# Convolution tables of the last chunk on GpSimd, ScalarE's dealt four to a chunk

**Profile.** How to read it: one execution, slowest core, us unless ns; L and a number is a source line. 1 busy time by engine, 2 the same in 40 slices (tenths; PEclk the granted TensorE clock), 3 DMA queues, 4 the chain that set the end, 5 groups by cost and what they waited for, 6 DMA issues and landing times.

```text
span 273.8 us, 4615 instructions; the slowest of 8 cores (271.0 to 273.8 us)
## 1 busy us (share of the span) xinstructions
PE 250.6 (92%) x1759; PEld 137.9 (50%) x1786; DVE 176.1 (64%) x288; ACT 152.3 (56%) x271; POOL 54.4 (20%) x105
## 2 busy tenths in 40 slices
PE   4478998798999999999999899999999999999991
PEld 1366448655644454444566554544544554554440
DVE  1642244365499999999985654355665657457883
ACT  2464348859822098753299925835624561562374
POOL 0335623354500000006100002101211120131331
PEclk9999999999999999999999999999999999999998
DMA  6999999400599967546698019341344642455435
GB/s 142 299 336 326 352 307 342 156 1 4 108 134 149 198 161 158 84 116 126 135 166 169 0 25 230 130 156 60 117 132 153 231 153 79 169 215 161 167 153 230
DMA packets 23336, 44.70 MB, mean 163 GB/s; under 512 B 9681, under 2 KB 13521, under 8 KB 23186
## 3 DMA queue, kind: packets, MB, share of 16 engines
q1 hardware_dynamic: 21538, 39.23, 47.3%
q0 software_dynamic: 1488, 4.85, 11.8%
q10 hardware_dynamic: 288, 0.33, 0.3%
HBM read 38.32 MB, written 10.93 MB: 180 GB/s over the span
## 4 chain that ended last, share of the span: by engine, by line
PE 82%; ACT 5%; DMA 5%; issue 2%; DVE 2%; POOL 1%; SPq 1%; ACTq 0%
PE PS L50 82%; DMA XA<-xp 5%; DVE HG L50 2%; ACT HG L50 2%; ACT HT L50 1%; POOL STAT L50 1%; SPq L50 1%; ACT U L50 0%; ACT TH L50 0%; ACT WT L50 0%; ACT XF L50 0%; DVE XR L50 0%; ACT SGP L50 0%; ACT HTH L50 0%; ACT JUNKB L50 0%
## 5 line engine op out<-in xcount | busy, mean ns | idle before, releaser
L50 PE MATMUL PS<-HT,WIN 128*128 128x512 bf16 (+1 forms) x813 | 145.6, 332 | 4.2 <-ACT HT L50 1.8
L50 PEld LDWEIGHTS PS<-HT,WIN 128*128 128x128 bf16 x832 | 70.8, 99 | 67.9 <-ACT HT L50 2.6
L50 ACT ACTIVATE JUNKB<-XR 128x1024 bf16<-128x1024 f32 (+1 forms) x20 | 17.7, 886 | 46.6 <-DVE XR L50 46.6
L50 ACT ACTIVATE WT<-WTAB,PP 128x384 bf16<-128x384 f32 x64 | 33.9, 605 | 4.7 <-DMA WTAB<-wtab 4.7
L50 DVE TENSOR_TENSOR XR<-PS,XR 128x512 f32<-128x512 f32 x32 | 22.0, 688 | 20.5 <-PE PS L50 20.4
L50 PE MATMUL PS<-WOUT,MIXC 128*128 128x512 bf16 x125 | 32.5, 379 | 0.2
L50 PE MATMUL PS<-WOUT,PL 128*128 128x512 bf16 x124 | 32.3, 379 | 0.2
L50 POOL TENSOR_SCALAR STAT<-STAT 128x1 f32<-128x1 f32 (+1 forms) x33 | 10.2, 310 | 105.6 <-ACT JUNKB L50 70.8
L50 DVE SCALAR_TENSOR_TENSOR HG<-XA,STAT,GB 128x1024 bf16<-128x1024 f32 x16 | 21.3, 1331 | 14.4 <-POOL STAT L50 14.3
L50 ACT ACTIVATE HT<-PS 128x1024 bf16<-128x1024 bf16 x16 | 16.3, 1026 | 12.7 <-PE PS L50 12.7
L50 ACT ACTIVATE HG<-XA 128x1024 bf16<-128x1024 f32 x16 | 16.9, 1058 | 8.8 <-DMA XA<-xp 7.0
(11 more groups left out here) (107 smaller groups left out, 258.3 us busy)
## 6 DMA issues: line engine op xcount, KB each, us to landing
XA<-xp SPq DMA_DIRECT2D x16, 512.0 KB, 15.4
XR<-xp SPq DMA_DIRECT2D x16, 512.0 KB, 3.8
STG<-w_in SPq DMA_DIRECT2D x12, 512.0 KB, 15.8
yp<-XR SPq DMA_DIRECT2D x12, 512.0 KB, 2.6
vdram<-VST SPq DMA_DIRECT2D x4, 520.0 KB, 4.6
VS<-vdram SPq DMA_DIRECT2D x4, 520.0 KB, 6.8
WIN<-w_in POOLq DMA_DIRECT2D x2, 1024.0 KB, 17.0
WOUT<-w_out POOLq DMA_DIRECT2D x1, 2048.0 KB, 19.1
```

Of the source, the lines that this page charges most:

```text
L50: ins = fn(*args, **kw)
```

**Starting point.**

| what | us |
|---|---|
| time, median of 3 runs | 275.06 (274.72 to 276.26) |
| the profiled execution's own time | 274.89 |
| its span in the trace, slowest core | 273.8 |
| PE busy | 250.6 (92%) |
| DVE busy | 176.1 (64%) |
| ACT busy | 152.3 (56%) |
| POOL busy | 54.4 (20%) |
| WT copies on ACT, x64 | 33.9 |

**Reference program.**

```python
def mixer_layer(x, pool_hist, conv_hist, p0, norm_g, w_in, pool_mix, pool_scale,
                dw_w, dw_b, ln_g, ln_b, pw_w, pw_b, w_out):
    h = rms_norm(x, norm_g)
    proj = jnp.einsum('btd,de->bte', h, w_in)          # (B, T, 2560)
    u, g_pool, v_a, v_b, g_conv = jnp.split(proj, ...)  # 512 channels each
    pooled = multiscale_pool(u_ext, p0, T)             # trailing means over 2, 4, 8, 16 frames
    pooled = jnp.einsum(..., pooled, pool_mix) * pool_scale
    pool_out = jax.nn.silu(g_pool) * pooled
    v = v_a * jax.nn.sigmoid(v_b)
    c = causal_dwconv(v_ext, dw_w, dw_b)               # depthwise, 31 taps
    c = jax.nn.silu(layer_norm(c, ln_g, ln_b))
    c = jnp.einsum('btc,ce->bte', c, pw_w) + pw_b
    conv_out = jax.nn.silu(g_conv) * c
    y = x + jnp.einsum('bte,ed->btd', jnp.concatenate([pool_out, conv_out], axis=-1), w_out)
    ...
# then y_prompt = rms_norm(yp, final_g), y_sample = rms_norm(ys, final_g), and the carried rows
```

**Patch.** The tables of chunk 7 are made by GpSimd, with eight `tensor_scalar` instructions behind its two last weight loads, after chunk 3's matmuls have ended; they have a semaphore of their own. ScalarE's 24 copies that are left for chunks 4 to 6 are dealt four after each gate, where the 32 of chunks 4 to 7 were dealt five.

```diff
--- before.py
+++ after.py
@@ -271,8 +271,8 @@
         uh, thh, vh, vs2, th, vst, halo = [sig(n) for n in ("uh", "thh", "vh", "vs2", "th", "vst", "halo")]
         psamp, pstep, cnt_s, cvs = [sig(n) for n in ("pool_samples", "pool_step", "counts", "conv_samples")]
         sgp, mixp, sgph, mixph, sgch = [sig(n) for n in ("sgp", "mixp", "sgph", "mixph", "sgch")]
-        wt, state, co, bns, mv, lneps, lnpow, nmr = [
-            sig(n) for n in ("wt", "state", "co", "bns", "mv", "lneps", "lnpow", "nmr")]
+        wt, wtp, state, co, bns, mv, lneps, lnpow, nmr = [
+            sig(n) for n in ("wt", "wtp", "state", "co", "bns", "mv", "lneps", "lnpow", "nmr")]
         cz, lnzh, lnot, lnoth, sgc, mixc, mixch = [
             sig(n) for n in ("cz", "lnzh", "lnot", "lnoth", "sgc", "mixc", "mixch")]
         xadd, osq, oeps, ors, osum, oscale, yscale, xfin = [
@@ -437,7 +437,7 @@
                 b = bank(('cv', ch, hf))
                 pe.wait_ge(d_vr[0], 2)
                 pe.wait_ge(d_vr[1], 3)
-                pe.wait_ge(wt, ch)
+                pe.wait_ge(wtp if ch == NCHUNK - 1 else wt, ch)
                 for gl in range(4):
                     g = ch * 8 + hf * 4 + gl
                     for bb in range(3):
@@ -867,10 +867,10 @@
             for c in (3, 2):
                 for q in range(4):
                     act_sgp(q, c)
-            copies = [(ch, j) for ch in range(4, NCHUNK) for j in range(8)]
+            copies = [(ch, j) for ch in range(4, NCHUNK - 1) for j in range(8)]
             for ch in range(NCHUNK):
                 act_sgp(ch % 4, 1 - ch // 4)
-                for c_, j in copies[5 * ch:5 * ch + 5]:
+                for c_, j in copies[4 * ch:4 * ch + 4]:
                     act_wt(c_, (j,))
             for m in range(4):
                 act_sgc(0, m)
@@ -1361,6 +1361,7 @@
             landed(pool, ('va', 3, 3))
             d_pww.inc(pool.run(nc.gpsimd.dma_start, out=PWW[:], in_=pww_d), 0)
             d_wout.inc(pool.run(nc.gpsimd.dma_start, out=WOUT[:], in_=wout_d), 0)
+            pool_wt(NCHUNK - 1)
             for q in (0, 'h', 1):
                 pool_ln_pow(q)
             for p in range(NPH - 4):
@@ -1394,6 +1395,15 @@
             sp.wait_ge(cast_p, 7)
             d_vr[s].inc(sp.run(nc.sync.dma_start, out=VS[32 * q:32 * q + 32, :, :],
                                in_=vd_d[q].rearrange("(g j) (a x) -> (j a) g x", j=8, a=4)), q)
+
+        def pool_wt(ch):
+            pool.wait_ge(d_pp, 0)
+            pool.wait_ge(d_wtab[WSLOT[ch]], ch)
+            landed(pool, ('cv', ch - 4, 1))
+            for j in range(8):
+                ins = pool.run(nc.gpsimd.tensor_scalar, out=WT[ch % 4][:, :, j * 16:(j + 1) * 16],
+                               in0=WTAB[WSLOT[ch]][:], scalar1=PP[:, 13 + j:14 + j], scalar2=None, op0=ALU.mult)
+            wtp.inc(ins, ch)
 
         def sp_wtab(ch):
             i = WSLOT[ch]
```

**Forecast.** The prediction took TensorE to set the pace where the change acts, with no slack behind chunk 7. A new 2.70 us wait less 1.70 gave +1.0 us: 276.05 us, predicted as 276.0 us, range 275.3 to 277.2.

**Effect.** Run time went up by 1.0%.

The kernel became slower: 278.21 us (276.81 to 279.75), where the kernel before took 275.29 us beside it. The ratio is 1.0101, with a 95% interval of 1.0063 to 1.0140; one slow execution of the kernel before, of 322.57 us, is left out of it. The prediction was 276.0 us, with a range of 275.3 to 277.2.

The account below looks back on a forecast made before the run.

Parts of the forecast that it names:

- Chunk 6 gets a wait of 2.70 us in place of chunk 7's: TensorE, convolution: four copies for chunk 6 run after chunk 5's gate, so it starts at about 155.76 instead of 153.06 us.
- GpSimd would be in time, at about 1.21 us a copy: GpSimd, chunk 7's tables: eight copies from about 144.7 us end near 154.4 us; late only if one took over 1.79 us.
- The strongest way to a clear slowdown: GpSimd held up by VectorE or strided bf16 output: at 2.1 us a copy it finishes at 161.5 us, time 278.5 us.
- Chunk 7 follows chunk 6 one pitch later, 3.28 us: TensorE, convolution: chunk 7 starts at 159.04 instead of 158.04 us, the pitch taken from the 9.85 us from chunk 3 to 6.
- The sum 2.70 - 1.70 = +1.0 us: Whole kernel: new wait at chunk 6 less 1.70, with no slack on TensorE behind chunk 7, gives 276.05 us.

**Why the prediction was wrong.**

The main cause of the loss is the dealing of ScalarE's table copies, by two costs that follow from one wait. ScalarE makes a batch of copies each time it has taken up a block of the pooling branch's gate, which TensorE computes behind each chunk of the convolution. With four copies to a gate, chunk 6 waits 2.55 us on TensorE, where before only chunk 7 waited 1.54 us; and behind the longer wait TensorE's granted clock falls to 0.50 on most cores (1.2 in place of 2.4 GHz), so that the next work takes about 1.65 us longer. With GpSimd's tables kept and ScalarE's copies dealt five to a gate, the kernel took 272.9 us, 0.85% below before; with four it takes 278.21 us, 1.0% above.

- **Chunk 6 gets a wait of 2.70 us in place of chunk 7's: right.** The prediction read from ScalarE's timeline that four copies for chunk 6 would stand behind chunk 5's gate. The trace shows chunk 6 shifted by 2.72 us (158.20, where one pitch, the usual time from one chunk's start to the next, after 152.20 would be 155.48 us); of that TensorE is idle for 2.55 us. A slip on the way changed nothing: before, the last copy for chunk 6 was the fourth of the batch after chunk 4's gate and not the fifth, and so ended about 0.5 us earlier than was said.
- **GpSimd would be in time, at about 1.21 us a copy: right.** A copy took 1.23 us, the eight 9.78 us, and they ended 6 us ahead of need. The strongest way to a clear slowdown was named as GpSimd being held up by VectorE or the strided output; that did not happen, and that its 278.5 us lies near the measured time is chance. A kernel with no table on GpSimd and the same 2.55 us wait at chunk 7 took 277.83 us, so that the loss doesn't need GpSimd.
- **Chunk 7 follows chunk 6 one pitch later, 3.28 us: this step failed.** It took the pitch from chunks that followed each other without a gap and used it behind a gap; what the idle time would do to TensorE's clock was put at nothing without a reason. On six of eight cores it was 4.88 to 4.98 us, on the other two 3.29 us. The eight gate matmuls in it took 3.57 us on the slowest core, against 1.89 us one chunk earlier, with the granted clock at 0.50 from 160 to 162 us of the span. Since the metric is the slowest core, the two that stayed at full clock didn't help.
- **The sum 2.70 - 1.70 = +1.0 us: right as far as it went, and short of a term.** With 11 matmuls put into the wait, so that TensorE was not idle and chunk 6 began no earlier, the clock stayed at 1.00 on every core and the kernel took 275.81 us, 0.43% or some 1.2 us above before. The sum with the missing term is 2.70 - 1.70 + 1.65 = 2.65 us, and the measured ratio of 1.0101 is 2.8 us. The traces give the same steps: from chunk 0's start to chunk 7's it is 22.98 us without any wait (GpSimd's tables, five copies to a gate), 24.68 us before, 25.70 us with the new wait filled, and in the changed kernel 25.7 us on the two cores that kept their clock and 27.28 to 27.39 us on the six that lost it.
- **Why the trace before gave no sign of it.** Its wait was 1.54 us, and no core lost its clock there. With the change's wait at chunk 6 brought back to 1.54 us and GpSimd at work, the kernel took 275.56 us, with the clock at 1.00 on all cores from 150 to 164 us. Where between 1.54 and 2.55 us of idle time the fall begins, and why two cores escaped in one trace, was not tried; in an earlier part that the change leaves as it was, core 0 of the same trace fell to 0.50 behind a wait of 2.25 us.

The Trainium skill, "TensorE: Matmul & The Clock Gate", section "What's actually happening", says that a gate lets through all or half of the array's clock pulses, by how busy the array has lately been. The traces here agree with the two levels and with idleness as what lowers the clock: 1.00 and 0.50 in the rows, the fall behind a 2.55 us wait on 14 of 16 cores of two kernels (one traced execution each), and none when the same time was filled with matmuls.

**What to carry to other kernels.**

When work is moved off an engine, the share dealt to each slot for the work that stays has to be laid against the deadline of each consumer again: here four to a slot in place of five pushed four copies behind a gate that comes after the consumer could start, and that alone turned 272.9 into 278.21 us. A wait on TensorE is priced with what follows it: look at the granted clock in the stretches behind the idle time on every core, and where the wait can't be removed, compare it with the same wait filled by matmuls whose results are overwritten, which gave back 0.6% here (a ratio of 1.0043 in place of 1.0101). A pitch read between chunks that follow without a gap need not hold behind one: it was 3.29 to 3.30 us behind a wait of 1.54 us, and 4.88 to 4.98 us on six of eight cores behind one of 2.55 us.

**What was not expected of the hardware.**

A wait of 2.55 us in a stage in which TensorE is otherwise always busy was enough for the lower clock, on six of eight cores in one kernel and eight of eight in another, while 1.54 us did it on none of sixteen in two kernels, in one traced execution of each. Which cores fall changes from one execution to the next: in others of the same two kernels single cores kept a granted clock of 0.999 over the whole span (core 2 in the execution of 276.98 us, cores 0 and 3 in that of 277.33 us), where a traced core that fell has 0.982 to 0.993. The length of the last wait alone doesn't decide it: in the kernel with all tables on ScalarE, core 0 was granted 0.56 from 20 to 22 us behind a wait of 1.20 us, near the start, where TensorE had been busy for only 1.07 of the 2.00 us before. The lower level lasted some microseconds of full work, in which a pitch of 3.28 us became 4.88 to 4.98 us: the fall cost 1.60 to 1.70 us, more than the 1.0 us of the extra wait.
